# Uneven token spans in the output projections of a hybrid diffusion trunk

### What does this kernel compute?

```python
# latent and context tokens run through the same trunk, each with its own conditioning
sh1, sc1, g1, sh2, sc2, g2 = jnp.split(mod, 6, axis=-1)
h = rmsnorm(x, norm_mix[l]).astype(f32) * (1.0 + sc1) + sh1
...
    mix = jnp.concatenate([o_ret, o_gm], axis=-1) @ ab_w_out[e].astype(f32)   # even layer
...
    mix = (jax.nn.gelu(gate_in) * (h_f + jnp.flip(h_b, 1))) @ lru_w_out[o].astype(f32)   # odd layer
x = x + (g1 * mix).astype(x.dtype)
h = rmsnorm(x, norm_mlp[l]).astype(f32) * (1.0 + sc2) + sh2
ff = jnp.square(jax.nn.relu(h @ mlp_w1[l].astype(f32))) @ mlp_w2[l].astype(f32)
x = x + (g2 * ff).astype(x.dtype)
```

### Which lines change?

The two output projections cut the tokens into 512, 512 and 128 columns, one PSUM bank each, and no longer into three spans of 384. The number of matmuls, weight loads and columns is the same. The edge between latent and context tokens now falls between the second and the third bank, so the residual update of an output tile is two instructions: one over 1,024 latent tokens in two banks, one over 128 context tokens. The MLP and all other projections keep their spans of 384.

```diff
+WIDE = 512
...
+        LATW = LAT // WIDE
+
+        def wide_pieces(s, t):
+            return (
+                (psum[:, s, 0:LATW, :], t[:, 0:LAT].rearrange("p (c t) -> p c t", c=LATW), 0),
+                (psum[:, s, LATW, 0:CTX], t[:, LAT:TOK], 1),
+            )
...
-            def three_passes(s, tiles, hi, lo, in_hi, in_lo, width=TOK, first=True, last=True, before=None, behind=None):
+            def three_passes(s, tiles, hi, lo, in_hi, in_lo, width=TOK, first=True, last=True, before=None, behind=None, step=CH):
...
-                            end = width if c == BANKS - 1 else (c + 1) * CH
-                            mm = pe.matmul(psum[:, s, c, 0:end - c * CH], w, v[:, k, c * CH:end],
+                            end = width if c == BANKS - 1 else (c + 1) * step
+                            mm = pe.matmul(psum[:, s, c, 0:end - c * step], w, v[:, k, c * step:end],
...
-            def project(i, items, item, per, unit, before=None, behind=None, width=COLS):
+            def project(i, items, item, per, unit, before=None, behind=None, width=COLS, step=CH):
...
-                                    before=before, behind=behind)
+                                    before=before, behind=behind, step=step)
...
-                                          first=early, last=not early, before=tile_ready)
+                                          first=early, last=not early, before=tile_ready, step=WIDE)
...
-                    project(None, 0, I + c, 0, U + c, width=TOK).then_inc(unit_done, 1)
+                    project(None, 0, I + c, 0, U + c, width=TOK, step=WIDE).then_inc(unit_done, 1)
...
-            def update(s, k, l, gate):
-
-                for src, dst, c in pieces(s, x[:, k, :]):
+            def update(s, k, l, gate, split=pieces):
+
+                for src, dst, c in split(s, x[:, k, :]):
...
-                    update(s, k, l, G1).then_inc(read_out[s], 1)
+                    update(s, k, l, G1, wide_pieces).then_inc(read_out[s], 1)
```

### What did one profiled run look like?

The page is one execution under the profiler, slowest core; times in us unless marked ns, Lnnn a source line. Parts: engine busy times, 40 slices in busy tenths (PEclk is TensorE's granted clock), DMA queues, the critical chain, the costliest instruction groups (busy, mean ns, idle before and its releaser), DMA issues.

```text
span 2733.3 us, 39975 instructions
## 1 busy us (share of the span) xinstructions
PE 2617.6 (96%) x14730; PEld 2533.4 (93%) x14730; DVE 1640.1 (60%) x3056; ACT 666.5 (24%) x1016; POOL 698.2 (26%) x395
## 2 busy tenths in 40 slices
PE   7999999899999999999999889789999999999998
PEld 4999999899999999999998778689999999999997
DVE  5878778458567567567586777855433343442444
ACT  5323223232101001001044544423110110110113
POOL 0221211222222222222223322422222232222321
PEclk9999999999999999999999999899999999999999
DMA  6422222312222222222222101121111111111111
GB/s 235 149 69 78 71 73 64 124 47 70 69 71 72 63 79 69 63 83 69 62 75 102 38 23 35 61 74 32 47 39 47 38 38 46 38 44 40 38 46 69
DMA packets 259139, 181.18 MB, mean 66 GB/s; under 512 B 9205, under 2 KB 253685, under 8 KB 258166
## 3 DMA queue, kind: packets, MB, share of 16 engines
q1 hardware_dynamic: 257924, 169.99, 20.2%
q10 hardware_dynamic: 1138, 10.21, 1.0%
HBM read 165.48 MB, written 14.69 MB: 66 GB/s over the span
## 4 chain that ended last, share of the span: by engine, by line
PE 87%; DVE 8%; issue 3%; ACT 1%; DMA 0%; ACTq 0%; DVEq 0%; POOL 0%; SPq 0%; POOLq 0%
PE psum L587 82%; PE psum L861 2%; DVE mod_sum L1227 1%; DVE work_f L1623 1%; DVE h_lo L1253 1%; DVE sumsq L1196 1%; PE mod_psum L612 1%; DVE x L1274 1%; PE psum L667 1%; DVE h_hi L1597 1%; DVE mod_sum L1222 0%; DVE s_bwd L1473 0%; PE psum L742 0%; ACT rate_f L1106 0%; PE ssq_psum L634 0%
## 5 line engine op out<-in xcount | busy, mean ns | idle before, releaser
L587 PE MATMUL psum<-h_hi,w_hi 128*128 128x384 f32 (+1 forms) x2880 | 680.8, 345 | 33.6 <-DVE h_lo L1253 23.9
L530 POOL CAST w_hi<-w_raw 128x1024 fp32r<-128x1024 f32 x184 | 193.8, 1053 | 1892.8 <-PE psum L587 1046.4
L587 PE MATMUL psum<-h_hi,w_lo 128*128 128x384 f32 (+1 forms) x2880 | 671.0, 341 | 0.0
L587 PE MATMUL psum<-h_lo,w_hi 128*128 128x384 f32 (+1 forms) x2880 | 670.0, 341 | 0.0
L587 PEld LDWEIGHTS psum<-h_hi,w_hi 128*128 128x128 f32 x2880 | 522.0, 191 | 45.7 <-issue 23.3
L587 PEld LDWEIGHTS psum<-h_hi,w_lo 128*128 128x128 f32 x2880 | 526.9, 191 | 0.0
L587 PEld LDWEIGHTS psum<-h_lo,w_hi 128*128 128x128 f32 x2880 | 526.8, 191 | 0.0
L1274 DVE SCALAR_TENSOR_TENSOR x<-psum,mod,x 128x768 f32<-128x768 f32 (+2 forms) x432 | 238.7, 611 | 478.4 <-PE psum L587 478.4
L532 POOL TENSOR_TENSOR w_lo<-w_raw,w_hi 128x1024 fp32r<-128x1024 f32 x184 | 444.9, 2418 | 14.7
L977 ACT ACTIVATE relu<-relu,bias 128x384 f32<-128x384 f32 x128 | 72.0, 610 | 1216.4 <-DVE relu L1325 1216.4
L587 PE MATMUL psum<-hid_hi,w_hi 128*128 128x384 f32 x1536 | 351.8, 336 | 2.8 <-DVE x L1274 2.8
(11 more groups left out here) (223 smaller groups left out, 1885.3 us busy)
## 6 DMA issues: line engine op xcount, KB each, us to landing
w_raw<-in_mlp_w SPq DMA_DIRECT2D x128, 512.0 KB, 3.9
mod_raw<-in_mod_w SPq DMA_DIRECT2D x160, 256.0 KB, 2.9
w_raw<-in_ab_w_in SPq DMA_DIRECT2D x24, 512.0 KB, 4.7
x_spill<-x ACTq DMA_DIRECT2D x2, 4608.0 KB, 13.9
w_raw<-in_lru_w_in SPq DMA_DIRECT2D x16, 512.0 KB, 3.9
x<-x_spill SPq DMA_DIRECT2D x2, 2880.0 KB, 9.6
x_rows<-in_x_sample SPq DMA_DIRECT2D x8, 512.0 KB, 7.5
scale_raw<-in_mod_w SPq DMA_DIRECT2D x8, 512.0 KB, 14.3
```

The lines of the kernel that those rows point to most:

```text
L530: pool.tensor_copy(w_hi[:, s, :], w_raw[:, s, :]).then_inc(hi_done, 1)
L587: mm = pe.matmul(psum[:, s, c, 0:end - c * CH], w, v[:, k, c * CH:end], start=(first and n == 0 and w is hi[k] and v is in_hi), stop=(last ...
```

### What were the times without the change?

| what | value |
|---|---|
| time, median of 3 runs | 2742.21 us (2736.62 to 2744.43) |
| profiled execution, its span | 2733.3 us |
| PE busy (matmul) | 2617.6 us, 96% |
| PEld busy (weight load, overlaps PE) | 2533.4 us, 93% |
| DVE busy | 1640.1 us, 60% |
| POOL busy | 698.2 us, 26% |
| ACT busy | 666.5 us, 24% |
| share of the chain that ended last: PE, DVE | 87%, 8% |
| granted TensorE clock in 40 slices | 9 tenths or more in 39, 8 in one |

### What happened to the run time?

Change in run time: +0.58%.

The changed kernel takes 2759.1 us (median of 4 runs, 2754.49 to 2761.83) against 2742.37 us before (4 runs beside it, 2736.62 to 2744.43). The ratio is 1.0058 with a 95% interval of 1.0043 to 1.0073: slower by about 16 us.

What follows compares the result with a forecast made beforehand. The prediction took TensorE to bound the kernel in the two output projections: about +15.5 us from longer matmul triples, about 1 us absorbed, 0.2 us saved on VectorE, sum +14 us, giving 2756 us, range 2746 to 2767 us.

Steps and rivals of the forecast that it cites:

- Where the cost lies: Two output projections: TensorE sets the time, unbroken matmul for six tiles running, 76.64 and 78.17 us; VectorE only waits.
- The triple: Three matmuls sharing 1,152 columns in the output projections: 573 ns, 39 to 41 ns more; 384 triples, about +15.5 us.
- The bound of 111 ns per load: Output projections: a weight load lets matmuls start every 111 ns at best, so 128 columns take 111 ns, not 71.
- the 18 ns left over at 384: Output-projection matmuls: about 18 ns fixed beside 160 ns for 384 columns, so 512 columns take 213 + 18 = 231 ns.
- What is absorbed: First tiles of the projections, which wait for operands anyway: about 1 us of the added time is absorbed there.
- VectorE's saved instruction: One fewer in each of 16 updates; only each layer's last is on the chain, perhaps 0.1 us each, 0.2 us in all.
- The other side: Output projections: loads run further ahead, triple stays 0.534 us, kernel about 2741 us; chance of within 0.3% was 0.14.
- the slow side: Output projections: short matmul runs at a worse rate than the load bound, adding to the 14 us; no separate chance.

### Why was the prediction right, and what it mis-sized?

**The main cause.** Every matmul brings its own load of a 128x128 weight block. The load starts when the matmul before it does, and in the projections, at the 2.4 GHz level, the load of a whole block is followed by the next after some 111 ns at the least. A 384-column matmul (177 ns) hides that; a 128-column one does not: where nothing holds it up, the next matmul starts 61 ns behind it. In each of the triples of 512 + 512 + 128 columns some 47 ns of a load stood open, so six output tiles in a row of the first layer took 83.41 us in place of 76.64 us, and the kernel 2759.1 us in place of 2742.4 us. With the weight block of the wide matmul behind the short one halved (and half of that matmul's output rows left out), and all else of the change kept, the six tiles took 76.31 us again and the kernel 2738.88 us, 0.9993 of the kernel before (0.9982 to 1.0004). With the block of the next wide matmul halved instead, it stayed at 2759.31 us.

The Trainium skill, on its page TensorE: Matmul & The Clock Gate, section LDWEIGHTS (loading the stationary operand), states that a load's time goes with the weight columns, divided by 1.2 GHz; an estimate from it is 107 ns for 128 columns and 53 ns for 64. At the 2.4 GHz level the traces agree in the pace: in the projections the next load starts 0.11 us behind that of a whole block at the closest, and 0.06 us behind that of half a block. The recorded durations are longer, 0.19 us and 0.13 to 0.14 us, half a block being shorter by 0.05 to 0.06 us.

**Where the cost lies: right.** The prediction put it in the uninterrupted matmuls of the two projections. From start to end the first projection grew by 9.1 us and the critical part of the second by 7.0 us; with 0.1 us saved by VectorE that makes 16.0 us, and the medians differ by 16.7 us (11.8 to 20.0 by the interval of the ratio).

**The triple: right in mechanism, sized too small.** It was put at 573 ns, 39 to 41 ns more than before; it measured 579 ns, 47 more. The bound of 111 ns per load, read from matmuls of two columns, held: 579 less two wide matmuls at 234 ns is 111. The mis-sized term is the wide matmul, taken as 512 columns at 2.4 GHz plus the 18 ns left over at 384, which makes 231 ns. It runs at 233 to 235 ns, although the granted clock was 1.00 in that stretch, the 2.4 GHz level. The prediction took the 18 ns as fixed; they grow with the columns: 128 columns take 61 ns where no load holds up the next matmul, 256 about 118 ns (529 less 234 and 177), 384 take 177 and 512 take 234, which is 8, 11, 17 and 21 ns over the columns. Why, no run here shows. The term is worth some 2 us in all.

**What is absorbed: right in kind, put too low.** About 1 us was expected. In the second layer the 42 triples that run ahead of the last mixer tile would have cost 42 x 47 ns = 2 us, and none of it is seen from the last mixer product on: TensorE's wait for that tile shrank from 6.14 to 5.05 us, and waits for earlier tiles took up the rest. So 384 - 42 = 342 triples paid, 342 x 47 ns = 16.1 us.

**VectorE's saved instruction: right, and smaller still.** The last update of a projection fell from 1.59 to 1.47 us, the 0.1 us foreseen for each layer. It counts once and not twice, since in the second layer the chain goes past it.

**The other side did not come about.** The prediction named loads that run further ahead than one matmul, which would have left the kernel at about 2741 us. The traces show the contrary: the load behind each short matmul begins with it, and in no triple of the first layer's six tiles ahead of it. Nor did the slow side, a short matmul at a worse rate than the load bound: its slot was the 111 ns of a load.

The forecast of 2756 us came as near to 2759.1 us as it did partly by luck: the wide matmul, put too low by some 2 us, and the absorbed part, put too low by some 1 us, have opposite signs.

### What carries over to other kernels?

Where each matmul loads its own weights, cut the moving columns so that no span streams in less time than a load: here 256 columns beside 512 and 384 cost nothing, 192 beside two of 480 cost about 6 us, and 128 beside two of 512 about 16 us. An average over the spans doesn't help, for the surplus of a wide matmul isn't carried over to a short one. And an instruction saved on an engine that waits anyway is worth only what of it lies on the chain, 0.1 us here against 16 us on TensorE.

### What did the runs show of the hardware?

The lost time is recorded one matmul late. The wide matmul behind the short one is listed as started 0.06 us after it, on time by its start, with a longer duration (0.45 against 0.40 us for the other wide one), and the gap appears in front of the next start. The Trainium skill, on its page TensorE: Matmul & The Clock Gate, section Architectural detail: the array is 16× 32×32, not 1× 128×128, states that a matmul can begin before its weight load completes. By its recorded start the trace agrees: the wide matmul starts at 550.66 us, 0.06 us into a load of 0.19 us that began at 550.60. That its columns flow from there on is not shown, and the gap of 0.29 us to the next start speaks against it.

The busy shares hid the bound. Before the change weight loads were busy for 93% of the span, and yet in the two projections none was exposed; after it they were busy for 92%, and in 342 triples an exposed load cost time. The pace of loads is read from their starts where matmuls are short, not from their busy time.

At the 1.2 GHz level the exposed load costs more than twice as much. Shortly behind its start the first projection runs at a granted clock of 0.50, in the kernel before (494 to 498 us) as in the kernel after (498 to 502 us). Start to start a triple went there from 0.96 us (494.65 to 495.61) to 1.07 us (498.49 to 499.56), 0.11 us more, where it is 0.047 us at the 2.4 GHz level. Few triples run so slowly; the count of 342 x 47 ns leaves this out.
